# Expert weights of a mixture-of-experts trunk: four neighbouring rows of the down matrix per partition, and a column step in the gate and up products

### What is the reference?

```python
D_MODEL, SEQ, DEPTH, N_EXPERTS, EXPERT_FF = 1024, 256, 2, 32, 512

def hierarchical_moe(x, w_router_group, w_router_expert, w_gate, w_up, w_down):
    ...                      # top-1 of 4 groups, then top-2 of its 8 experts -> combine (t, 32)
    for e in range(N_EXPERTS):
        h = jax.nn.silu(t @ w_gate[e]) * (t @ w_up[e])      # (t, 1024) @ (1024, 512)
        out = out + combine[:, e:e + 1] * (h @ w_down[e])   # (t, 512) @ (512, 1024)
    return out.reshape(b, s, d)
```

### What does the change do?

The down matrix of an expert has 512 rows of 1024 values (4 KB). Before, partition p gets rows p, 128 + p, 256 + p, 384 + p; after, it gets rows 4p to 4p + 3, which lie next to each other in memory (16 KB). So that the hidden values stand in the same order, part number `part` of the gate and up products takes the columns part, part + 4, part + 8, ... instead of 128 neighbouring ones. The matmuls are the same in number and shape. Gate and up are fetched as before, eight neighbouring rows of 2 KB per partition.

```diff
-                    src = w[l, e].rearrange("(j p) d -> p j d", p=P) if mat == 2 else \
+                    src = w[l, e].rearrange("(p j) d -> p j d", p=P) if mat == 2 else \
                         w[l, e].rearrange("(p k) f -> p k f", k=K)
...
-                    fill(n + 2, w_down[l, e].rearrange("(j p) d -> p j d", p=P), tall(n + 2))
+                    fill(n + 2, w_down[l, e].rearrange("(p j) d -> p j d", p=P), tall(n + 2))
...
-                                src = w[l, e].rearrange("(j p) d -> p j d", p=P)
+                                src = w[l, e].rearrange("(p j) d -> p j d", p=P)
                                 dst = xb.rearrange("p (j d) -> p j d", j=4)
...
                         last = pe.matmul(GU[CAP * part:CAP * (part + 1), lo:lo + FP], block_of(k),
-                                         w_of(k)[:, FP * part:FP * (part + 1)], start=k == 0, stop=k == K - 1)
+                                         w_of(k)[:, part::NP], start=k == 0, stop=k == K - 1)
```

### What does the profiler show before the change?

How to read it: one execution, slowest core, us unless ns; L and a number is a source line. 1 busy time by engine, 2 the same in 40 slices (tenths; PEclk the granted TensorE clock), 3 DMA queues, 4 the chain that set the end, 5 groups by cost and what they waited for, 6 DMA issues and landing times.

```text
span 1148.4 us, 29926 instructions
## 1 busy us (share of the span) xinstructions
PE 857.3 (75%) x13677; PEld 699.7 (61%) x13678; DVE 255.2 (22%) x628; ACT 212.1 (18%) x436; POOL 5.1 (0%) x31
## 2 busy tenths in 40 slices
PE   5999789577577676677579997886766676676873
PEld 5888777356455455555369986765554554554652
DVE  5666411011011010110057634110110110110111
ACT  5574211000000000001163331110000000000011
POOL 1000000000000000000000000000000000000000
PEclk9999789888998888899979997898888897888898
DMA  9953999999999999999996469999999999999995
GB/s 335 378 177 138 380 413 423 422 423 422 423 425 421 421 421 421 423 418 421 406 389 242 165 235 391 422 422 423 420 421 422 424 421 419 423 423 424 421 417 239
DMA packets 70651, 438.56 MB, mean 382 GB/s; under 512 B 5424, under 2 KB 6988, under 8 KB 53708
## 3 DMA queue, kind: packets, MB, share of 16 engines
q1 hardware_dynamic: 69020, 437.07, 93.2%
q10 hardware_dynamic: 1584, 0.79, 0.3%
HBM read 436.80 MB, written 1.05 MB: 381 GB/s over the span
## 4 chain that ended last, share of the span: by engine, by line
SPq 48%; PE 26%; DMA 18%; DVE 3%; ACT 2%; issue 2%; ACTq 0%; DVEq 0%
SPq L318 48%; PE psum L1152 8%; DMA ring<-in_w_up 8%; PE psum L1291 4%; PE psum L1184 4%; DMA ring<-in_odd_w_in 3%; DMA ring<-in_w_down 3%; DMA ring<-in_w_gate 3%; PE psum L1326 2%; PE psum L1167 2%; PE psum L1298 2%; PE psum L1306 1%; ACT ring_halves L493 1%; PE psum L1368 1%; DMA ring<-in_even_w_in 1%
## 5 line engine op out<-in xcount | busy, mean ns | idle before, releaser
L1291 PE MATMUL psum<-ring,m 128*32 128x128 f32 x7936 | 297.7, 314 | 188.6 <-DMA ring<-in_w_up 104.4
L1291 PEld LDWEIGHTS psum<-ring,m 128*32 128x32 f32 x7936 | 259.4, 127 | 232.3 <-DMA ring<-in_w_up 120.2
L1298 PE MATMUL psum<-ring,m 128*32 128x256 f32 x2048 | 127.2, 389 | 46.4 <-ACT m L645 24.4
L1033 DVE TENSOR_TENSOR m<-psum,m 128x128 f32<-128x128 f32 x64 | 18.6, 291 | 612.5 <-ACT m L641 612.5
L1298 PEld LDWEIGHTS psum<-ring,m 128*32 128x32 f32 x2048 | 63.9, 111 | 92.7 <-ACT m L645 36.3
L1152 PE MATMUL psum<-scr_halves,ring_halves 128*128 128x256 f32 x768 | 109.2, 290 | 4.3 <-DVE hn_halves L748 3.6
L641 ACT ACTIVATE m<-psum 128x128 f32<-128x128 f32 x64 | 17.8, 278 | 483.5 <-PE psum L1291 483.5
L1152 PEld LDWEIGHTS psum<-scr_halves,ring_halves 128*128 128x128 f32 x768 | 103.5, 199 | 5.2 <-DVE ring_halves L719 4.0
L1326 PE MATMUL psum<-m,hn 128*128 128x96 f32 x704 | 95.6, 301 | 12.6 <-ACT m L643 9.5
L1326 PEld LDWEIGHTS psum<-m,hn 128*128 128x128 f32 x704 | 92.0, 215 | 17.7 <-ACT m L643 14.4
L1306 PE MATMUL psum<-m 32*128 32x256 f32 x1056 | 84.9, 437 | 2.7 <-issue 1.7
(11 more groups left out here) (174 smaller groups left out, 493.4 us busy)
## 6 DMA issues: line engine op xcount, KB each, us to landing
ring<-in_w_down SPq DMA_DIRECT2D x64, 2048.0 KB, 34.1
ring<-in_w_gate SPq DMA_DIRECT2D x62, 2048.0 KB, 36.5
ring<-in_w_up SPq DMA_DIRECT2D x62, 2048.0 KB, 30.4
ring<-in_odd_w_in SPq DMA_DIRECT2D x6, 2048.0 KB, 20.5
ring<-in_even_w_in SPq DMA_DIRECT2D x4, 2048.0 KB, 17.0
ring<-in_even_w_out SPq DMA_DIRECT2D x2, 2048.0 KB, 20.3
ring<-in_odd_w_out SPq DMA_DIRECT2D x2, 2048.0 KB, 16.1
ring<-in_even_w_in SPq DMA_DIRECT2D x2, 1024.0 KB, 8.6
```

The lines of the kernel that those rows point to most:

```text
L1291: last = pe.matmul(GU[CAP * part:CAP * (part + 1), lo:lo + FP], block_of(k), w_of(k)[:, FP * part:FP * (part + 1)], start=k == 0, stop=k = ...
L1298: last = pe.matmul(YB[CAP * part:CAP * (part + 1), 0:DP], hhT[:, CAP * f:CAP * (f + 1)], w[:, f, DP * part:DP * (part + 1)], start=f == 0, ...
```

### What were the times without the change?

| | |
|---|---|
| median of 3 runs | 1148.78 us (1147.63 to 1151.47) |
| span of the profiled execution | 1148.4 us |
| PE busy | 857.3 us (75%) |
| PEld busy | 699.7 us (61%) |
| DVE / ACT busy | 255.2 us (22%) / 212.1 us (18%) |
| DMA moved | 438.56 MB, mean 382 GB/s |
| main DMA queue, share of 16 engines' span | 93.2% |
| chain that ended last | SP queue 48%, PE 26%, DMA 18% |

### Faster or slower?

About level: a run takes 0.45% less time than it did.

The changed kernel took 1143.79 us (1143.19 to 1144.35, 4 runs) against 1148.65 us for the kernel before, timed beside it: a ratio of 0.9955 (95% interval 0.9942 to 0.9968), so 5 us faster.

A forecast was written before the change was run, and what follows sets the result against it. The stream of expert weights was taken to bound the kernel; 0.21 us less per down matrix times 58 experts took 12 us off, with the step's cost hidden, giving 1137 us, range 1130 to 1165.

The forecast's parts named there:

- The price of the fetch: Down-matrix transfers: 5.11 us against 4.90 us for a gate-and-up pair's half share, 0.21 us saved for 58 experts, 12 us.
- The price of the step: Gate and up products: reading columns 16 bytes apart costs TensorE an unknown amount, left open; before, 4.8 us per expert.
- The step that failed: Gate and up products: up to twice the time hides behind transfers; an expert takes 13.7 us at full clock against 14.9.
- The rival in the prediction: Gate and up products three times as long, 18.0 us per expert, TensorE the limit, about 1330 us; chance of slower 0.26.

The follow-up runs named there:

- the fetch alone: The changed kernel with its gate and up products reading neighbouring columns again, the new down fetch kept; 1136.62 us, ratio 0.9895 against the kernel before.

### Why was the prediction right about the fetch and wrong about the sum?

I forecast 1137 us, 12 us faster, the whole gain of the fetch; 1143.8 us came out, 5 us faster.

**The price of the fetch** was right. I read from the starts of the gate and up products that a down matrix takes 0.21 us longer to fetch than the others, and put 12 us on the 58 experts that are fetched while the transfers are the limit. With the new fetch and the old products the kernel took 1136.6 us, 13.3 us less than before, at 14.68 instead of 14.91 us per expert.

**The price of the step** in the columns that the gate and up products read was left open, and it came out at nearly double: a product of one matrix takes 3.87 us instead of 1.96 us at the full clock.

**The step that failed** is "up to about twice the time hides behind the transfers, since nine slots of weights let TensorE run late". It compared rates only: TensorE 13.7 us for an expert with doubled products, the transfers 14.9 us. As rates these were good; TensorE, where it waited for nothing, came out at 12.8 us per expert (739.73 to 778.02 us is three of them), and in the middle of the stage the doubled products hide completely. But a stage also has a start and an end, and there the longer products delay the stage:

- At the start the nine slots are taken, and once the transfers under way have landed, nothing moves until the first product gives a slot back. With the product twice as long, the first fetch of the stage is issued 4.09 us after the stage's start instead of 2.16 us.
- At the end the order of the fetches is not that of the products throughout: the gate and up weights of the 28th of the 32 experts are fetched early in the layer, into other buffers, so the last five experts have 13 matrices left to fetch and 15 to multiply. With products of the old length TensorE still waits 2.57 us for the last down matrix; with doubled ones it comes late itself, and the transfers are done while it works.

**The main cause of the measured outcome** is therefore a full gain of 13.3 us at the transfers, of which the doubled products take 8 us back at the two ends of both expert stages, 4.1 us per layer: a stage took 427.5 and 428.5 us with the change, 423.4 and 424.4 us with the fetch alone. That the ends carry it is shown by a kernel that kept the step of four in the 24 middle experts of each layer and read neighbouring columns in the first three and the last five: it took 1137.4 us, like the fetch alone, although its products still cost 127 us more TensorE time than before. Of the 4.1 us per layer, 1.9 us is the later first fetch: halfway through a stage the weights land 1.93 and 1.97 us later than with the fetch alone, counted from the stage's start. The other 2.2 us arise behind that point, where the last down product no longer waits for its weights.

The rival in the prediction, products three times as long that make TensorE the limit at 1330 us, did not come: the factor is 2, and TensorE held the stage up only at its ends.

### What carries over to other kernels?

A longer product is free in a stage bound by transfers only where it waits for a transfer: price the first item (what gives the first buffer back when all are full) and the last items (what is still to be done when the last transfer has landed) by themselves, beside the rates of the steady part. A layout that gains in the fetch and costs in the reads may be split: keep the cheap reads where nothing hides them. The kernel that showed what this is worth kept the new fetch for those eight experts too, so its result is not the reference's. With the right result they need the old fetch, and at 0.23 us each for the five of them per layer that are fetched while the transfers are the limit, some 2 of the 8 us would go again; this is an estimate from the two paces, and no run here shows it. And before a step in a moving operand is taken, look whether a smaller one does nearly the same for the fetch: two neighbouring rows per partition and a step of two columns took 1141.4 us, two thirds of the fetch's gain, and the products cost 4% more instead of 97%.

### What did the runs show of the hardware?

**Step and time of a float32 product.** Neighbouring columns 1.96 us, a step of 8 bytes 2.04 us, a step of 16 bytes 3.87 us, for the same 64 matmuls at the full clock. The Trainium skill, "Advanced Engine Details and Errata", section SBUF Cachelines, says that SBUF has lines of 16 bytes and that at least two hits on a line are needed to absorb the access latency. The three times agree: a step of 8 bytes hits each line twice, one of 16 bytes once.

**The price of a run.** 384 runs fewer per expert saved 0.23 us (14.91 against 14.68 us), 256 fewer saved 0.16 us (14.91 against 14.75). If the runs are spread evenly over the 16 DMA engines, these are 24 and 16 runs fewer for each, and both savings come to about 10 ns per run on its engine, between runs of 4, 8 and 16 KB. This is an estimate from the paces; what in the transfer costs it, no run here shows.

**A large share of the chain that was no cost.** In the kernel before, the chain that ended last lay 48% with the SP queue, whose issue of a gate fetch took 10 to 13 us in the steady part. With 128 runs per down matrix the same instruction takes 0.33 us, in the changed kernel and with the fetch alone, and the share is gone; with two rows the issues take 2.7 to 6.9 us in the second layer's steady part. The whole gain of the fetch was 13.3 us, so the share was no price. The step with the old fetch shows it within one stage: up to 800 us its gate fetches are issued in 0.33 to 0.34 us, from 900 us on in 10 to 13 us, and the transfers run at 421 GB/s (730 to 790 us) and 422 GB/s (900 to 1000 us). The long issues did not delay the stream; that they were held up by transfers already queued is my reading, not shown.
